# Twelve modulation tiles move from the third SwiGLU block into the attention block

## The chip, the cores and the metric

The kernel runs on the 8 cores of one Trainium2 chip, the same program on each; there is no exchange between them. The metric is the time of one execution on the device, in microseconds, of the slowest core. A core has TensorE (matmuls), VectorE, ScalarE, GpSimd and SyncE. In the profile they are PE (with PEld for its weight loads), DVE, ACT, POOL and SP. Each engine runs its own list of instructions in order and waits on semaphores for the others.

## The reference, cut to what matters

Two layers of a diffusion backbone. Each layer is SwiGLU block, token mixer, SwiGLU block; the mixer of the first layer is a gated recurrence, that of the second is attention. So there are four SwiGLU blocks and six sub-layers. Every sub-layer is modulated: a vector made from the condition gives a shift, a scale and a gate for each of the 1024 channels.

```
def modulation(cvec, w, b):
    m = jax.nn.silu(cvec) @ w + b                 # 1024 -> 9 * 1024, per layer
    return m.reshape(cvec.shape[0], N_SUB, 3, D_MODEL)

x = x + 0.5 * gate(m, 0) * swiglu(rmsnorm(x) * (1 + scale(m, 0)) + shift(m, 0))
x = x +       gate(m, 1) * mixer(...)
x = x + 0.5 * gate(m, 2) * swiglu(rmsnorm(x) * (1 + scale(m, 2)) + shift(m, 2))
```

The modulation depends on the condition alone, not on x. So its matmuls can stand anywhere ahead of the sub-layer that uses them.

## The kernel before, in words

A core works on 1024 tokens. The residual stream lies in SBUF as 8 tiles of 128 channels, in two halves of 512 tokens. Cores 0 and 1 hold a latent sequence each, the others hold context sequences.

**Modulation tiles.** The modulation weights of both layers are cut into 72 tiles of 128 x 2048, 36 per layer. In HBM a tile is float32; the load makes it bf16, 512 KB. Tiles 60 to 71 belong to the last sub-layer, the fourth SwiGLU block. A tile gives 2 x 128 outputs by 16 matmuls of one moving column (the condition), and VectorE adds the bias. `pe_mod` (line 477) does one tile in the next PSUM bank of the ring; `dve_mod` (line 1383) adds for one tile. `pe_mods` (line 493) does several tiles in one named bank, and `dve_mods` (line 1390) waits for the last of them and adds for all at once. `pe_mods` waits for the bank ahead of the first tile, and for its load ahead of each tile. The recurrence uses this second form.

**Weight slots.** All large weights go through 13 slots of SBUF (units), each of which holds one tile of any kind. The Python program plans every load in advance. `plan(key, last_use, among)` (line 384) gives a load the slot whose present content has the smallest last use, a tuple (stage, step, ...); of equals `min` takes the lowest number. It notes what the slot held before, and appends the load to a list:

```
def plan(key, last_use, among=range(NUNIT)):
    i = min(among, key=lambda u: until[u])
    slot_before[key] = holder[i]
    until[i], holder[i] = last_use, key
```

GpSimd (`pool_program`, line 1980) issues the loads in the order of this list. Ahead of each it waits until the last matmul that reads the slot's earlier content is done (`slot_done`). It cannot pass a load that waits. Around the edit the list runs: gate/up tiles of the third SwiGLU block (44 steps) mixed with modulation tiles, its eight down tiles (`dn`), six q/k/v tiles (`wq`: 4 and 5 give keys and values, 0 to 3 queries), two loads of cached values, four output tiles of attention (`wo`), and the gate/up tiles of the fourth block. Slots 9 to 12 are lent to the attention's own tiles, so `wq` is planned among slots 0 to 8 only.

**The third SwiGLU block** (`pe_ffn(2)`). Gate/up: 44 steps of 16 matmuls of 512 columns; behind steps 11, 14, 17, ... stand modulation tiles, two at a time (`mods_after`, line 406), 22 in all. Down projection: 2 x 8 groups of 22 matmuls; behind each of the first six stands one more (`mods_down`, line 416), together tiles 44 to 71. In the second half of the down projection `pe_front` (line 866) already makes keys, values and queries of the first half of the tokens.

**The attention block** (`pe_att`, `act_att`, `dve_att`). 96 items, eight groups G of 12; an item is 2 matmuls for scores (`qk`), an exponential on ScalarE, and 8 matmuls with values (`pv`). Scores use banks 0 to 3, two per item in turn; output sums use banks 4 to 6. The first group is written out by hand, since keys, values and queries of the second half of the tokens are still to be made: `pe_kv(4..7)` waits for VectorE's part of the normalised input (`h_own`), and `pe_turn_k(1, 0)`, which turns the keys of the second half, waits for VectorE's rotated keys. From item 8 on a loop runs: `qk` two items ahead, one small job between, `pv`. `wo` is read in groups 6 and 7 and behind them.

Of the kernel before, what the change touches and what calls it, by code (L numbers as in the profile page):

```python
# [28 lines left out]
NUNIT = 13  # L29
UNIT = FC * 128  # L30
TILE2K = 2048
EARLY = 5
# [39 lines left out]
def build_program():  # L72
# [43 lines left out]
    with stack:  # L116
# [267 lines left out]
# [4 lines that stand above are left out]
            slot_total[i] += 16  # L388
            slot_want[key] = (i, slot_total[i])
            loads.append(key)  # L390

        def lend(first, key, last_use):

            for i in range(first, NUNIT):
                until[i], holder[i] = last_use, key
# [3 lines left out]
                [(j, tt) for j in range(EARLY, FC) for tt in range(TT)]  # L399
        last_step = {j: k for k, (j, _) in enumerate(steps)}  # L400

        MOD_FFN = {0: (8, 11, 1), 2: (44, 22, 6)}

        MOD_AT_LRU = [20, 20, 26, 26, 32, 32, 38, 38, 44]

        def mods_after(f, k):

            if f not in MOD_FFN:
                return []
            m0, n, _ = MOD_FFN[f]  # L410
            each = 2 if n > 11 else 1
            i = (k - 2 * EARLY - 1) // 3
            at = k > 2 * EARLY and (k - 2 * EARLY - 1) % 3 == 0 and i < 11
            return [m0 + each * i + e for e in range(each)] if at else []

        def mods_down(f, do):
            if f not in MOD_FFN:
                return []
            m0, n, n2 = MOD_FFN[f]
            return [m0 + n + do] if do < n2 else []  # L420
# [37 lines left out]
        plan_ffn(2, 3)  # L458
        for n_ in (4, 5, 0, 1, 2, 3):
            plan(("wq", n_), (4, 5 if n_ < 4 else 1), range(NUNIT - 4))  # L460
        lend(NUNIT - 4, "att tiles", (4, 8))
        for q in range(4):
            plan(("wo", q), (4, 10))
# [65 lines left out]
        def pe_sumsq(s, tt, dc):  # L529

            if added(s, tt) and dc < N_ADDED:
                return
            b = (2 if s == N_ATT + 1 else 6) + tt
            first = dc == (N_ADDED if added(s, tt) else 0)
            if first:
                _, _, freed = banks.take(("ss", s, tt), freed=(rstd_at[s], 2 * tt + 1), fixed=b, counts=False)
                if freed:
                    PE.wait_ge(*freed)
                if s == 0 and tt == 0:
                    PE.wait_ge(ones_at, 1)  # L540
            i = tt * DC + dc
            if first and added(s, tt):
                PE.wait_ge(sq_added[s], (N_ADDED - 1) * (tt + 1))
                PE.matmul(ps[b][:], ones_b[:], sqb[:], start=True, stop=False)
            PE.wait_ge(squared[s], i + 1)
            PE.matmul(ps[b][:], ones_b[:], (sqx[dc - 4] if s == N_ATT + 1 and tt == 0 and dc >= 4 else sq[i % 4])[:],
                      start=(first and not added(s, tt)),
                      stop=(dc == DC - 1)).then_inc(sq_summed[s], 1)
# [339 lines left out]
        def pe_att():  # L888
# [28 lines left out]
                    slot_done[key] = [(full[b], n)]  # L917

            pe_sumsq(s, 1, 6)
            pe_sumsq(s, 1, 7)  # L920
            pe_turn_q(1)
            banks.skip.clear()
# [72 lines left out]
            pv(0)  # L995
            qk(3)
            pv(1)
            pe_kv(4, 0)
            pe_kv(5, 1)
            pv(2)  # L1000
# [7 lines left out]
            pv(4)  # L1008
            qk(7)
            pv(5)  # L1010
            pe_turn_k(1, 0)
            pv(6)
            qk(8)
# [737 lines left out]
        def dve_q_turned(tc):  # L1751
            p, s_full, n = whole(("qT", tc))
            DVE.wait_ge(s_full, n)
            DVE.tensor_copy(out=qT[:, :, tc * 128:(tc + 1) * 128],
                            in_=p.bitcast(BF16).rearrange("p (a c) -> p a c", a=NH)).then_inc(qT_at, 1)
# [58 lines left out]
        def dve_att():  # L1814
            s = N_ATT

            def times_rstd(dc):

                n = H_ATT.index(dc)
                if dc == 4:  # L1820
                    DVE.wait_ge(rope_at, 20)
                if dc >= 6:
                    DVE.wait_ge(h_own, dc - 5)
                DVE.wait_ge(x_new[s - 1], 8 + dc + 1)
                DVE.tensor_tensor(out=own[dc % 2], in0=xT[:, dc, half(1)], in1=rstd[:, half(1)],
                                  op=ALU.mult).then_inc(xn_at[s], 1)

            def apply_own(dc):
                DVE.wait_ge(xn_at[s], 8 + H_ATT.index(dc) + 1)
                DVE.wait_ge(coef_at[s], 2)  # L1830
                DVE.tensor_scalar(out=hT[:, dc, half(1)], in0=own[dc % 2], scalar1=coef[:, 0, dc:dc + 1],  # L1831
                                  scalar2=coef[:, 1, dc:dc + 1], op0=ALU.mult, op1=ALU.add).then_inc(h_own, 1)

            def o_scale(G):
                for bo in range(3):
                    w = 3 if bo < 2 else 2
                    p, s_full, n = whole(("o", G, bo))
                    p3 = p[:, 0:w * (HD + 1)].rearrange("p (a d) -> p a d", a=w)
                    if bo < 2:
                        DVE.wait_ge(s_full, n)  # L1840
                    else:
                        DVE.wait_ge(pv_done, KC * (G + 1))
                    if bo == 0 and G >= 2:
                        DVE.wait_ge(oT_at, G - 1)
                    DVE.wait_ge(o_at, 3 * G + bo)
                    DVE.reciprocal(out=rc[:, bo * 3:bo * 3 + w], in_=p3[:, :, HD:HD + 1].rearrange("p a d -> p (a d)"),
                                   ).then_inc(o_rec, 1)
                    DVE.wait_ge(o_rec, 3 * G + bo + 1)
                    DVE.tensor_tensor(out=osc[G % 2][:, bo * 3:bo * 3 + w, :], in0=p3[:, :, 0:HD],  # L1849
                                      in1=rc[:, bo * 3:bo * 3 + w].unsqueeze(2).broadcast_to([128, w, HD]),  # L1850
                                      op=ALU.mult).then_inc(o_at, 1)

            def o_turned(G):
                p, s_full, n = whole(("oT", G))
                DVE.wait_ge(s_full, n)
                g, sg_ = G % 2, G // 2
                DVE.tensor_copy(out=oT[:, g * 4:(g + 1) * 4, sg_ * SEG:(sg_ + 1) * SEG],
                                in_=p.bitcast(BF16).rearrange("p (a c) -> p a c", a=4)).then_inc(oT_at, 1)

            def new_x_and_square(do):  # L1860
                dve_resid(s, ("wo",), 0, do)
                DVE.wait_ge(x_new[s], do + 1)
                if do == 0:
                    wait_square_used(DVE, s, 15)
                DVE.tensor_tensor(out=(sq[do] if do < 4 else sqx[do - 4])[:], in0=xT[:, do, half(0)],
                                  in1=xT[:, do, half(0)], op=ALU.mult).then_inc(squared[s + 1], 1)


            dve_k_turned(0)
            dve_q_turned(0)  # L1870
            dve_q_turned(1)
            own = [w[:].rearrange("p a d -> p (a d)") for w in (qo, qs)]
            dve_xn(s, 1, 0)
            dve_xn(s, 1, 1)
            times_rstd(4)
            dve_xn(s, 1, 2)
            apply_own(4)
            dve_xn(s, 1, 3)
            times_rstd(5)
            times_rstd(6)  # L1880
            apply_own(5)
            times_rstd(7)
            apply_own(6)
            apply_own(7)
            DVE.wait_ge(h_own, 4)
            dve_q(2, 0)
            for p in range(2, 4):
                dve_k_sums(p)
                dve_k(2 * p)
                dve_k(2 * p + 1)  # L1890
            dve_k_turned(1)
            dve_q(2, 1)
            dve_q_turned(2)
            for G in range(1, 6):
                o_scale(G - 1)
                dve_q(G + 2, 0)
                o_turned(G - 1)
                dve_q(G + 2, 1)
                dve_q_turned(G + 2)
            dve_coef_g(s, 1.0)  # L1900
            dve_coef(s + 1)
            for G in range(6, 8):
                d0 = (G - 6) * 4
                o_scale(G - 1)
                new_x_and_square(d0)
                o_turned(G - 1)
                for do in range(d0 + 1, d0 + 4):
                    new_x_and_square(do)
            o_scale(7)
            o_turned(7)  # L1910
            for dc in range(DC):
                dve_xn(s + 1, 0, dc)
                if dc % 2 == 1:
                    dve_resid(s, ("wo",), 1, dc // 2)
            for do in range(4, DC):
                dve_resid(s, ("wo",), 1, do)
# [232 lines left out]
```

## Time and profile before

| | before |
|---|---|
| median of 3 runs | 1425.18 us (1423.87 to 1425.77) |
| the profiled execution | 1423.84 us |
| its span (slowest core, 7) | 1422.8 us |
| spans of the 8 cores | 1419.4 to 1422.8 us |
| granted TensorE clock, mean | 0.953 to 0.956 of full speed |
| TensorE busy | 1293.1 us, 91% |
| VectorE, ScalarE busy | 552.4 us, 547.3 us |
| loads of modulation tiles | 72 of 512 KB |

A span runs from the first to the last instruction of a core; the execution's own time is 1.0 us longer. All rows are of core 7, the slowest. Times in rows are microseconds from the span's start. In a timeline a row is a run of like instructions: start, length, engine, source line, tiles, count, and in brackets how long the engine stood idle before and for whom. A matmul's end is modelled: it lasts longer than the distance to the next, so distances are read from start to start. "PEclk" is the granted clock of TensorE as a share of full speed, "DMA share" the busy share of the core's 16 DMA engines.

### The profile page before, as it was taken

The page shows a single profiled execution, that of the slowest core. Times are in us where ns is not written, and L with a number is a line of the kernel's source. Part 1 is how long each engine was busy: PE and PEld are TensorE (multiplying, and loading weights), DVE is VectorE, ACT ScalarE, POOL GpSimd, SP SyncE. Part 2 cuts the span into 40 slices and gives each one's busy share as a digit, 9 for nine tenths or more (in the row PEclk, how much of TensorE's full clock was granted, in tenths as well). Part 3 has the DMA queues.
Part 4 walks back from the last instruction along what each step waited for, and adds up shares of the span by engine and source line. Part 5 has one row for each costly group of instructions (what it writes and reads, how often), then busy time and mean ns, then how long its engine had stood idle before and what let it go on. Part 6 is the DMA issues. An engine that isn't in the chain of part 4 may idle for free.

```text
span 1422.8 us, 21431 instructions; the slowest of 8 cores (1419.4 to 1422.8 us)
## 1 busy us (share of the span) xinstructions
PE 1293.1 (91%) x7696; PEld 641.2 (45%) x7696; DVE 552.4 (39%) x930; ACT 547.3 (38%) x721; POOL 119.9 (8%) x229
## 2 busy tenths in 40 slices
PE   3799999956667999999999999999799999999997
PEld 2444444422223444444444444455566644444444
DVE  2412122347887631212332222257655453211233
ACT  3711111358897631111341112143688754111122
POOL 2111100001111100000001111110000001000000
PEclk9799999978776999999999999999999999999999
DMA  8999770215778964651338998950200336463002
GB/s 187 168 170 165 136 122 15 38 30 78 111 116 141 173 112 82 109 93 30 60 59 133 162 164 133 170 100 23 60 2 2 61 60 111 82 104 60 1 15 104
DMA packets 41662, 133.14 MB, mean 94 GB/s; under 512 B 7704, under 2 KB 10960, under 8 KB 41432
## 3 DMA queue, kind: packets, MB, share of 16 engines
q0 software_dynamic: 33168, 119.81, 51.6%
q1 hardware_dynamic: 7664, 11.73, 2.6%
q8 instruction: 66, 1.08, 0.3%
q10 hardware_dynamic: 728, 0.23, 0.1%
q14 instruction: 36, 0.29, 0.1%
HBM read 245.22 MB, written 6.32 MB: 177 GB/s over the span
## 4 chain that ended last, share of the span: by engine, by line
PE 76%; ACT 11%; DVE 7%; issue 5%; ACTq 1%; DMA 1%; DVEq 0%
PE pss L571 40%; PE pss L606 20%; PE pss L957 3%; PE pss L815 2%; PE pss L982 2%; PE pss L913 2%; ACT s_hT L1098 2%; DVE s_xn L1450 1%; PE pss L700 1%; PE pss L488 1%; ACT s_ra L1223 1%; ACT s_ra L1217 1%; ACT s_tm L1228 1%; PE pss L713 1%; ACT s_tm L1226 1%
## 5 line engine op out<-in xcount | busy, mean ns | idle before, releaser
L571 PE MATMUL pss<-s_hT,s_unit 128*128 128x512 bf16 x2816 | 617.5, 381 | 7.7 <-ACT s_hT L1098 5.4
L571 PEld LDWEIGHTS pss<-s_hT,s_unit 128*128 128x128 bf16 x2816 | 274.5, 98 | 338.5 <-issue 15.4
L606 PE MATMUL pss<-s_act,s_unit 128*128 128x512 bf16 x1408 | 308.9, 379 | 0.0
L1565 DVE TENSOR_TENSOR s_act<-s_sg,pss 128x512 bf16<-128x512 f32 x176 | 120.5, 687 | 467.7 <-PE pss L571 435.8
L1164 ACT ACTIVATE s_sg<-pss 128x512 f32<-128x512 f32 x176 | 104.4, 596 | 454.1 <-PE pss L571 454.1
L606 PEld LDWEIGHTS pss<-s_act,s_unit 128*128 128x128 bf16 x1408 | 137.2, 98 | 161.8
L1080 ACT ACTIVATE s_sq<-s_xT 128x512 bf16<-128x512 f32 x104 | 63.8, 628 | 277.2 <-DVE s_xT L1467 270.4
L1467 DVE SCALAR_TENSOR_TENSOR s_xT<-pss,s_coefg,s_xT 128x512 f32<-128x512 f32 x96 | 70.8, 749 | 209.4 <-PE pss L606 185.6
L1304 ACT ACTIVATE s_PT<-pss,s_maskb 128x1024 bf16<-128x1024 f32 x96 | 103.3, 1113 | 27.4 <-PE pss L957 26.6
L1993 POOL DMA_DIRECT2D s_unit<-ffn_w_gu x88 | 46.8, 541 | 520.4 <-PE pss L571 206.1
L700 PE MATMUL pss<-s_hT,s_unit 128*128 128x512 bf16 x256 | 67.6, 429 | 8.9 <-ACT s_hT L1098 7.4
L1098 ACT ACTIVATE s_hT<-s_xn,s_coef 128x512 bf16<-128x512 f32 x84 | 63.8, 807 | 26.1 <-DVE s_xn L1450 26.1
L1450 DVE TENSOR_TENSOR s_xn<-s_xT,s_rstd 128x512 f32<-128x512 f32 x84 | 56.1, 689 | 40.0 <-ACT s_rstd L1090 30.2
L713 PE MATMUL pss<-s_xcb,s_gw 128*128 128x512 bf16 x64 | 28.0, 560 | 45.1 <-ACT s_xcb L1209 33.2
L982 PE MATMUL pss<-s_Vt,s_PT 128*128 128x129 bf16 x768 | 60.4, 222 | 0.6 <-DVE s_osc L1849 0.6
L1991 POOL DMA_DIRECT2D s_unit<-mod_w x72 | 38.6, 545 | 258.5 <-PE pss L700 111.4
L982 PEld LDWEIGHTS pss<-s_Vt,s_PT 128*128 128x128 bf16 x768 | 51.5, 99 | 18.1 <-issue 2.4
L700 PEld LDWEIGHTS pss<-s_hT,s_unit 128*128 128x128 bf16 x256 | 27.7, 109 | 49.9 <-issue 28.2
L815 PE MATMUL pss<-s_unit,s_hT 128*128 128x256 bf16 x384 | 45.9, 276 | 4.1 <-DVE s_hT L1831 2.4
L957 PE MATMUL pss<-s_qT,s_kT 128*128 128x512 bf16 x128 | 38.9, 389 | 6.9 <-ACT s_PT L1304 4.4
L815 PEld LDWEIGHTS pss<-s_unit,s_hT 128*128 128x128 bf16 x384 | 37.9, 99 | 13.3 <-issue 5.7
L749 PE MATMUL pss<-s_yT,s_unit 128*128 128x512 bf16 x128 | 33.2, 416 | 3.9 <-DMA s_unit<-lru_w_out 2.3
(176 smaller groups left out, 850.8 us busy)
## 6 DMA issues: line engine op xcount, KB each, us to landing
s_unit<-ffn_w_gu POOLq DMA_DIRECT2D x88, 512.0 KB, 9.7
s_unit<-mod_w POOLq DMA_DIRECT2D x72, 512.0 KB, 10.4
s_unit<-ffn_w_down POOLq DMA_DIRECT2D x32, 704.0 KB, 7.0
s_xtok<-xin SPq DMA_DIRECT2D x8, 512.0 KB, 11.4
s_unit<-lru_w_in POOLq DMA_DIRECT2D x16, 256.0 KB, 6.4
s_unit<-att_w_qkv POOLq DMA_DIRECT2D x6, 512.0 KB, 15.5
s_unit<-lru_w_out POOLq DMA_DIRECT2D x4, 512.0 KB, 8.5
s_unit<-att_w_o POOLq DMA_DIRECT2D x4, 512.0 KB, 6.3
```

Source lines behind the costliest of these rows:

```text
L571: mm = PE.matmul(ps[b][:], sv[:, dc, g, :], hT[:, dc, half(tt)], start=(dc == 0), stop=(dc == DC - 1))
L606: mm = PE.matmul(ps[b][:], sv[:, fc, :], act[tt][:, fc, :], start=(fc == 0), stop=(fc == FC - 1))
L700: mm = PE.matmul(ps[b - 1 + tt][:], sv[:, d2, :], hT[:, d2, half(tt)], start=(d2 == 0), stop=(d2 == DC - 1))
L815: mm = PE.matmul(ps[b][:, h2 * 256:(h2 + 1) * 256], hT[:, dc, tc * 128:(tc + 1) * 128], sv[:, dc, :], start=(dc == 0), stop=(dc == DC - 1))
L957: mm = PE.matmul(ps[b0 + j][:], key, qT[:, g * 4 + j * 2:g * 4 + j * 2 + 2, sg_ * SEG:(sg_ + 1) * SEG], start=True, stop=True)
L982: mm = PE.matmul(po, PT[i % 3][:, a * 128:(a + 1) * 128], Vt[:, kc, g, 0:HD + 1], start=(kc == 0 and a % 3 == 0), stop=(kc == KC - 1 and a ...
L1098: ACT.activation(out=hT[:, dc, half(tt)], in_=xn[i % 2][:], func=AF.Identity, bias=coef[:, 1, dc:dc + 1], scale=coef[:, 0, dc:dc + 1]).the ...
L1164: ACT.activation(out=sg[k % 4][:], in_=p[:], func=AF.Silu).then_inc(silu_at[f], 1)
L1304: ACT.activation(out=PT[i % 3][:], in_=ps_s[i % 2][:], func=AF.Exp, bias=mb[:, col:col + 1], scale=SCALE).then_inc(p_at, 1)
L1450: DVE.tensor_tensor(out=xn[i % 2][:], in0=xT[:, dc, half(tt)], in1=rstd[:, half(tt)], op=ALU.mult).then_inc(xn_at[s], 1)
L1467: DVE.scalar_tensor_tensor(out=xT[:, do, half(tt)], in0=p[:], scalar=coefg[:, do:do + 1], in1=xT[:, do, half(tt)], op0=ALU.mult, op1=ALU.a ...
L1565: DVE.tensor_tensor(out=act[tt][:, j, :], in0=sg[k % 4][:], in1=p[:], op=ALU.mult).then_inc(prod_at[f], 1)
```

## The change

Tiles 60 to 71 leave the third SwiGLU block: `mods_after` stops after eight places (16 tiles), and `mods_down` has none. They are planned behind the six `wq` loads, among slots 0 to 8, with last uses (4, 0), (4, 1/3) and (4, 2/3), ahead of the `wo` loads. TensorE works on them in three calls of `pe_mods`: 60 to 62 in bank 4 ahead of the last column sum (`pe_sumsq(s, 1, 7)`), 63 to 65 in bank 1 ahead of `pe_kv(4, 0)`, and 66 to 71 in bank 1 ahead of `pe_turn_k(1, 0)`. VectorE has three calls of `dve_mods` at places to match.

```
-        MOD_FFN = {0: (8, 11, 1), 2: (44, 22, 6)}
+        MOD_FFN = {0: (8, 11, 1), 2: (44, 16, 0)}
+        MOD_AT_ATT = [60, 63, 66, 72]
-            at = k > 2 * EARLY and (k - 2 * EARLY - 1) % 3 == 0 and i < 11
+            at = k > 2 * EARLY and (k - 2 * EARLY - 1) % 3 == 0 and i < n // each
         for n_ in (4, 5, 0, 1, 2, 3):
             plan(("wq", n_), (4, 5 if n_ < 4 else 1), range(NUNIT - 4))
+        for g in range(3):
+            for m in range(MOD_AT_ATT[g], MOD_AT_ATT[g + 1]):
+                plan(("mod", m), (4, g / 3), range(NUNIT - 4))
         lend(NUNIT - 4, "att tiles", (4, 8))
# pe_att
             pe_sumsq(s, 1, 6)
+            pe_mods(MOD_AT_ATT[0], MOD_AT_ATT[1], 4)
             pe_sumsq(s, 1, 7)
             pe_turn_q(1)
...
             pv(1)
+            pe_mods(MOD_AT_ATT[1], MOD_AT_ATT[2], 1)
             pe_kv(4, 0)
...
             pv(5)
+            pe_mods(MOD_AT_ATT[2], MOD_AT_ATT[3], 1)
             pe_turn_k(1, 0)
# dve_att
             dve_q_turned(0)
+            dve_mods(MOD_AT_ATT[0], MOD_AT_ATT[1])
             dve_q_turned(1)
...
             DVE.wait_ge(h_own, 4)
+            dve_mods(MOD_AT_ATT[1], MOD_AT_ATT[2])
             dve_q(2, 0)
...
+            dve_mods(MOD_AT_ATT[2], MOD_AT_ATT[3])
             dve_k_turned(1)
```

## Rows read from the trace of the kernel before

**Rows 1.** The page: the chain that ended last, by engine.

```profile
PE 76%; ACT 11%; DVE 7%; issue 5%; ACTq 1%; DMA 1%; DVEq 0%
```

**Rows 2.** Busy time by stretch; the header row names the columns.

```profile
core 7: us, PE busy (x) PEld busy (x) DVE busy (x) ACT busy (x) POOL busy (x), PEclk, DMA share, GB/s
...
850.00:900.00 50.00, 50.00 (x347) 24.37 (x346) 10.27 (x25) 10.00 (x15) 7.94 (x15) 1.00 0.88 140
...
1010.00:1014.90 4.90, 1.05 (x10) 0.66 (x10) 3.78 (x14) 2.96 (x6) 0.00 (x0) 0.87 1.00 166
1014.90:1020.50 5.60, 5.24 (x31) 3.29 (x32) 3.67 (x7) 1.99 (x4) 0.00 (x0) 0.51 0.60 175
...
1020.00:1150.00 130.00, 120.66 (x1180) 83.39 (x1179) 67.26 (x133) 102.59 (x117) 2.12 (x4) 1.00 0.10 18
```

**Rows 3.** Timeline of TensorE in the third SwiGLU block (L488 is a modulation tile).

```profile
868.67 0.94 PE L488 MATMUL pss<-s_scs,s_unit 128*128 128x1 bf16 x32
869.48 10.52 PE L571 MATMUL pss<-s_hT,s_unit 128*128 128x512 bf16 x48
...
907.73 0.54 PE L488 MATMUL pss<-s_scs,s_unit 128*128 128x1 bf16 x16
908.14 4.91 PE L606 MATMUL pss<-s_act,s_unit 128*128 128x512 bf16 x22
```

**Rows 4.** Timeline of TensorE at the start of the attention block.

```profile
987.60 0.38 PE L546 MATMUL pss<-s_sq,s_ones_b 128*128 128x512 bf16 x1 [1.83 <-ACT s_sq L1080]
...
990.97 2.97 PE L815 MATMUL pss<-s_unit,s_hT 128*128 128x256 bf16 x16
...
998.10 3.65 PE L815 MATMUL pss<-s_unit,s_hT 128*128 128x256 bf16 x32 [2.39 <-DVE s_hT L1831]
...
1006.42 1.91 PE L815 MATMUL pss<-s_unit,s_hT 128*128 128x256 bf16 x16
...
1010.28 0.59 PE L957 MATMUL pss<-s_qT,s_kT 128*128 128x512 bf16 x2 [0.63 <-ACT s_PT L1304]
...
1014.97 1.01 PE L862 MATMUL pss<-s_ident_b,s_knr 128*128 128x128 bf16 x8 [3.64 <-DVE s_knr L1784]
```

**Rows 5.** Timeline of ScalarE in the same stretch: exponentials of scores.

```profile
995.78 2.12 ACT L1304 ACTIVATE s_PT<-pss,s_maskb 128x1024 bf16<-128x1024 f32 x2
...
1008.91 1.11 ACT L1304 ACTIVATE s_PT<-pss,s_maskb 128x1024 bf16<-128x1024 f32 x1 [0.97 <-PE pss L957]
...
1010.45 1.11 ACT L1304 ACTIVATE s_PT<-pss,s_maskb 128x1024 bf16<-128x1024 f32 x1
```

**Rows 6.** Timeline of GpSimd: two issues of loads.

```profile
908.82 0.53 POOL L2001 DMA_DIRECT2D s_unit<-att_w_qkv  x1 [4.62 <-PE pss L488]
...
938.79 0.55 POOL L2005 DMA_DIRECT2D s_unit<-att_w_o  x1 [2.95 <-PE pss L606]
```

**Rows 7.** Landing times of loads, us from the issue: three at 1107.0, others by window.

```profile
s_unit<-ffn_w_gu POOLq DMA_DIRECT2D x1, 512.0 KB, 6.8
s_unit<-ffn_w_gu POOLq DMA_DIRECT2D x2, 512.0 KB, 8.3
s_unit<-ffn_w_gu POOLq DMA_DIRECT2D x2, 512.0 KB, 11.2
...
DMA to landing us min/median/max: 5.0/5.3/5.6
...
s_unit<-att_w_o POOLq DMA_DIRECT2D x1, 512.0 KB, 7.5
...
DMA to landing us min/median/max: 6.3/8.8/13.0
...
s_unit<-lru_w_out POOLq DMA_DIRECT2D x1, 512.0 KB, 6.8
```

**Rows 8.** Timelines of TensorE and GpSimd where TensorE waited for a load.

```profile
46.73 0.57 PE L488 MATMUL pss<-s_scs,s_unit 128*128 128x1 bf16 x16 [1.47 <-DMA s_unit<-mod_w]
...
449.90 1.59 POOL L2003 DMA_DIRECT2D s_unit<-lru_w_out  x3 [10.72 <-PE pss L505]
...
456.91 7.89 PE L749 MATMUL pss<-s_yT,s_unit 128*128 128x512 bf16 x28 [2.26 <-DMA s_unit<-lru_w_out]
```

More of the change, by code:

```diff
@@ L400, in build_program @@
         last_step = {j: k for k, (j, _) in enumerate(steps)}
-        MOD_FFN = {0: (8, 11, 1), 2: (44, 22, 6)}
+        MOD_FFN = {0: (8, 11, 1), 2: (44, 16, 0)}
         MOD_AT_LRU = [20, 20, 26, 26, 32, 32, 38, 38, 44]
+        MOD_AT_ATT = [60, 63, 66, 72]
         def mods_after(f, k):
@@ L412, in mods_after @@
             i = (k - 2 * EARLY - 1) // 3
-            at = k > 2 * EARLY and (k - 2 * EARLY - 1) % 3 == 0 and i < 11
+            at = k > 2 * EARLY and (k - 2 * EARLY - 1) % 3 == 0 and i < n // each
             return [m0 + each * i + e for e in range(each)] if at else []
@@ L460, in build_program @@
             plan(("wq", n_), (4, 5 if n_ < 4 else 1), range(NUNIT - 4))
+        for g in range(3):
+            for m in range(MOD_AT_ATT[g], MOD_AT_ATT[g + 1]):
+                plan(("mod", m), (4, g / 3), range(NUNIT - 4))
         lend(NUNIT - 4, "att tiles", (4, 8))
@@ L919, in pe_att @@
             pe_sumsq(s, 1, 6)
+            pe_mods(MOD_AT_ATT[0], MOD_AT_ATT[1], 4)
             pe_sumsq(s, 1, 7)
@@ L997, in pe_att @@
             pv(1)
+            pe_mods(MOD_AT_ATT[1], MOD_AT_ATT[2], 1)
             pe_kv(4, 0)
@@ L1010, in pe_att @@
             pv(5)
+            pe_mods(MOD_AT_ATT[2], MOD_AT_ATT[3], 1)
             pe_turn_k(1, 0)
@@ L1870, in dve_att @@
             dve_q_turned(0)
+            dve_mods(MOD_AT_ATT[0], MOD_AT_ATT[1])
             dve_q_turned(1)
@@ L1885, in dve_att @@
             DVE.wait_ge(h_own, 4)
+            dve_mods(MOD_AT_ATT[1], MOD_AT_ATT[2])
             dve_q(2, 0)
@@ L1890, in dve_att @@
                 dve_k(2 * p + 1)
+            dve_mods(MOD_AT_ATT[2], MOD_AT_ATT[3])
             dve_k_turned(1)
```

## The prediction

> **What bounds the kernel now.** I read the page first, then a table of stretches, then the timelines of TensorE, ScalarE and GpSimd around the two places of the edit, and last the landing times of loads. The page says that three quarters of the chain that ended last are TensorE's matmuls [rows 1]. An average hides that the two places are unlike, so the table of stretches comes next [rows 2]. In the third SwiGLU block TensorE is busy for all 50.00 us of 50.00: work taken away there is worth its full duration. In the first part of the attention block it is not: between 1010.0 and 1014.9 it works for 1.05 us of 4.90. The timeline names the holes [rows 4]: 1.83 us before the last column sum (waiting for ScalarE's square), 2.39 us before `pe_kv(4, 0)` (waiting for VectorE's `h_own`), 3.64 us before `pe_turn_k(1, 0)` (waiting for VectorE's rotated keys). The three new calls of `pe_mods` stand exactly ahead of these. So the matmuls would fit; what has to be asked is when their weights arrive.
>
> **What is removed.** A modulation tile is 16 matmuls of one column. In the dense stretch a pair of them moves the next SwiGLU matmul from 868.67 to 869.48, 0.81 us, and a single one from 907.73 to 908.14, 0.41 us [rows 3]. Twelve tiles leave: three pairs behind steps 35, 38 and 41 (2.43 us) and six singles in the down projection (2.46 us). TensorE is never idle there, so the block ends 4.9 us sooner. Twelve small VectorE adds become three; VectorE is far from full there, so that is worth nothing. The down and q/k/v loads move ahead in GpSimd's queue, and nothing waited for them.
>
> **Which slots the moved loads get.** This is the step that I rest the forecast on, and it is worked out from `plan` alone. When tile 60 is planned, the nine slots allowed hold wq 4 and 5 (last use (4, 1)), wq 0 to 3 ((4, 5)) and the down tiles 1, 2 and 3 of the block, in slots 8, 0 and 1 ((3, 2, 1) to (3, 2, 3)). The smallest last use is taken, and of equals the lowest slot. So 60, 61, 62 go to slots 8, 0, 1. They are now due (4, 0), still the smallest: 63, 64, 65 go to 0, 1, 8. Those are due (4, 1/3), below the (4, 1) of wq 4: 66, 67, 68 go to 0, 1, 8, due (4, 2/3). Then 69 takes slot 0, which stays the lowest of the equals, so 70 takes slot 0 and 71 takes slot 0 again. Each load waits until TensorE has read the tile before it in the slot. So 66, 69, 70 and 71 share one buffer, and all four are read in one call: three times TensorE must finish a tile, GpSimd issue a load, the load land, and TensorE go on. Behind that, in GpSimd's order, stand wo 0 to 3 and the loads of the fourth SwiGLU block. In the trace wo 0 was issued at 938.79 [rows 6], but it is read only in the last two of the eight groups of the attention loop, which begins after 1020; some 95 us later costs it nothing.
>
> **Group 1 (60 to 62): nothing.** Their loads wait for down tiles 1 to 3, as the first three wo loads did; the first of these was issued at 938.79 [rows 6], the third two down tiles and two pairs of `pe_kv` later, near 955, 30 us before group 1 is read. It is read from about 985.7, where the hole of 1.83 us begins (987.60 - 1.83 [rows 4]): 3 x 0.41 = 1.23 us, inside it. `pe_turn_q(1)` now has the same bank and waits for VectorE's add of some 0.2 us. Bounds 0 to 0.6; taken as 0, since group 2 waits for loads anyway.
>
> **Group 2 (63 to 65).** Its loads wait for group 1's reads, which end at 986.6 to 987.1 (61 first, then 62). From TensorE's last matmul of a tile to GpSimd's next issue the trace has 907.73 + 0.54 to 908.82, 0.55 us [rows 3, 6]; issues then follow each other by 0.5, so they start at 987.2, 987.7 and 988.2. Where loads are issued back to back, the first lands after 6.8 us, two have a mean of 8.3 (so the second 9.8), the second and third 11.2 (so the third 12.6) [rows 7]; a fourth ran behind these, so I take a little less, 12.2: it lands at 1000.4, is seen 0.2 us later (a load issued at 449.90 landed after 6.8, at 456.7, and its reader began at 456.91 [rows 7, 8]) and takes 0.57. TensorE is free at 1001.2 instead of 998.10: 3.1 us. `dve_mods` stands ahead of `dve_q(2, 0)` on VectorE, so q(2, 0), the sums of keys behind it and ScalarE's squares that wait for q move by the same amount, beside TensorE and not on top. TensorE also stands still longer here, about 5 us in pieces. After the hole of 3.64 us the granted clock was 0.51 of full speed, the lower of its two levels (1.2 of 2.4 GHz) nearly throughout [rows 2]. Sixteen q/k/v matmuls took 2.97 us at 990.97, shortly after the holes around 988, against 1.91 us at 1006.42, 1.06 more [rows 4]. I add one such loss, 1.0. Group 2 costs 4.1 us. Bounds: 0.1 if all loads were there (the bank is free when the exponential of 995.78 ends at 996.9 [rows 5], and 1.23 us from 997.0 ends at 998.2), and 6 if both pairs of `pe_kv` ran at the lower clock.
>
> The Trainium skill ("TensorE: Matmul & The Clock Gate", section "HAM oscillation") says that short bursts of matmuls with waits for DMA between them keep falling back to the low clock. By it I would price group 2 at the upper end, 2 us more than I do; the trace is divided, since the hole of 2.39 us before 998.10 was followed by 3.65 us for 32 matmuls [rows 4], full speed.
>
> **Group 3 (66 to 71).** In times of before, plus the shift of group 2: the bank is free when the exponential that starts at 1010.45 ends, 1011.56 [rows 5]; TensorE follows an exponential by 0.26 (1008.91 + 1.11 to 1010.28 [rows 4, 5]), so tile 66 starts at 1011.8 and ends at 1012.4. 67 and 68 are there and run while 69 is fetched. One round: 0.55 to the issue, the landing, 0.2 to TensorE, 0.57 for a tile (46.73, a tile that came after such a wait [rows 8]). Lone loads land after 5.0 to 5.6 us, 5.3 in the middle [rows 7], and I take 5.3, with 0.7 more once, since the DMA engines are full in 1010 to 1014.9 [rows 2], in part with the stores of keys and values, which stay, and a load issued at 1006.24 took 7.5 [rows 7]. A round is 6.6, three are 19.9, with the 0.7 they end at 1033.0, where `pe_turn_k(1, 0)` started at 1014.97: 18.0 us, of which the old hole of 3.64 is already taken off. Nothing on TensorE's queue can pass; ScalarE has no scores to work on; VectorE stands at `dve_mods` with `dve_k_turned(1)` behind it. Bounds: landings of 5.0 give 16.4, landings of 7.5 each 23.9.
>
> By the Trainium skill ("DMA: Bandwidth & Descriptors", section "Anatomy of one DMA") a load costs about 2.0 us plus its bytes over 436 GB/s; the 1.05 MB that a tile has in HBM would make 4.4 us, an estimate, 0.9 less per round, and the time 2.7 us lower. The trace's shortest is 5.0, so I stay with the rows.
>
> **The sum.** -4.9 + 4.1 + 18.0 = +17.2 us. The profiled execution took 1423.84 us (span 1422.8), the median of the runs is 1425.18, 1.34 above it. So 1441.0 for such an execution and 1442.4 us as the median. Ends: -4.9 + 0.1 + 16.4 = +11.6, 1436.8; -4.9 + 6 + 23.9 = +25.0, 1450.2.
>
> **Rivals.** *All is covered.* The holes of 1.83, 2.39 and 3.64 us hold the tiles' 1.23, 1.23 and 2.46 us, and only the saving is left: 1425.2 - 4.9 = 1420.3, faster. For it: TensorE's idle rows. It decides at tile 71: it must be read by 1015.0, so its load must be issued by 1015.0 - 0.57 - 0.2 - 5.3 = 1008.9, before group 3 is reached at all. With three slots for 69 to 71 in place of one that is still missed: loads at 1012.9 to 1014, the third landing 12.2 later, give -4.9 + 4.1 + 12 = +11, 1436. Only free slots would do, and `plan` gives none. Chance 0.04, of which 0.01 ends within the noise since group 2 alone eats the gain.
>
> *The delay is absorbed later.* From 1020 to 1150 TensorE is busy for 120.66 of 130.00 us [rows 2], 9.3 us idle. If all of that vanished, +17.2 - 9.3 = +7.9, 1433.1. Against it: those holes wait for ScalarE's exponentials of scores that TensorE itself has just made, so they move with it. Chance 0.06.
>
> *Longer rounds.* The loads of the third SwiGLU block land after 8.8 us in the middle [rows 7]. With that a round is 10.1, the three 30.4, ending at 1042.8: -4.9 + 4.1 + 27.8 = +27.0, 1452.2. Against it: those loads queue behind each other, these are alone. Chance 0.06.
>
> **How the numbers follow.** Forecast 0.84, rivals 0.04, 0.06, 0.06. About 0.2% (2.9 us) is what a measurement of this kernel can tell from no change. Faster 0.03, within 0.01, slower 0.96. The range 1434 to 1450 holds the forecast's ends but for its last tenths, and leaves out most of the rivals.
>
> **What would show it.** The third SwiGLU block ends 4.9 us sooner, with 44 steps and no single tiles between down tiles. Then lone groups of 16 one-column matmuls on TensorE after 1005, three of them each behind a wait for `mod_w` of 5 to 6 us, and GpSimd's issues of 69, 70 and 71 some 6.6 us apart. Group 2 shows a wait for `mod_w` before its third tile of about 3 us. wo is issued after all that. I am wrong if `pe_turn_k(1, 0)` starts less than 15 us later than before when the 4.9 us are taken off, or if the G loop behind it is shorter than before.

## The result and the profile after

The changed kernel takes 1441.39 us (median of 4, 1440.25 to 1442.28) against 1425.18 us of the kernel before: 1.0115 times as long, 95% interval 1.0095 to 1.0135, so 16.2 us slower. Forecast were 1442.4 us and +17.2. In some executions the cores of one die run at a lower granted clock and take some per cent longer; all medians and differences here and below leave these out.

The chain that ended last, by engine, has a new member. Where [rows 1] had 1% of DMA, the page of the changed kernel has 5%:

```profile
PE 74%; ACT 10%; DVE 6%; DMA 5%; issue 4%; POOL 0%; SPq 0%; DVEq 0%; ACTq 0%; POOLq 0%
```

Not all of that is the change's. Followed in order of time, this chain runs over two loads at the start of the kernel (12.20 us for `xin` at 4.67, 30.32 us for a SwiGLU tile at 21.77), where the chain of before went another way. Of the change are the four loads of modulation tiles, 11.39 + 8.57 + 5.08 + 5.12 = 30.2 us, 2.1%.

The slowest core is now core 1. Its timeline of TensorE at the start of the attention block answers to [rows 4] (L510 is `pe_mods`, L820 the q/k/v matmuls, L867 the turn of keys):

```profile
980.33 1.34 PE L510 MATMUL pss<-s_scs,s_unit 128*128 128x1 bf16 x48
982.35 0.38 PE L551 MATMUL pss<-s_sq,s_ones_b 128*128 128x512 bf16 x1 [0.68 <-ACT s_sq L1088]
982.95 0.61 PE L856 MATMUL pss<-s_ident_b,s_qr 128*128 128x128 bf16 x8 [0.22 <-DVE s_modv L1409]
...
992.01 0.95 PE L510 MATMUL pss<-s_scs,s_unit 128*128 128x1 bf16 x32 [1.85 <-ACT s_PT L1312]
994.38 0.56 PE L510 MATMUL pss<-s_scs,s_unit 128*128 128x1 bf16 x16 [1.42 <-DMA s_unit<-mod_w]
994.80 5.93 PE L820 MATMUL pss<-s_unit,s_hT 128*128 128x256 bf16 x32
...
1010.79 1.34 PE L510 MATMUL pss<-s_scs,s_unit 128*128 128x1 bf16 x48 [0.49 <-ACT s_PT L1312]
1020.58 0.56 PE L510 MATMUL pss<-s_scs,s_unit 128*128 128x1 bf16 x16 [8.45 <-DMA s_unit<-mod_w]
1026.89 0.57 PE L510 MATMUL pss<-s_scs,s_unit 128*128 128x1 bf16 x16 [5.75 <-DMA s_unit<-mod_w]
1033.25 0.57 PE L510 MATMUL pss<-s_scs,s_unit 128*128 128x1 bf16 x16 [5.79 <-DMA s_unit<-mod_w]
1033.68 1.01 PE L867 MATMUL pss<-s_ident_b,s_knr 128*128 128x128 bf16 x8
```

The first group lies in its hole: 0.68 of the 1.83 us is left. The second waits for its third load in this core and in four others; in cores 0, 4 and 6 it waits for no load. The third reads 66, 67, 68 at once and then, in every core, stands before 69, 70 and 71, each time for a load. GpSimd's timeline has the other side; beside [rows 6], its issues of these three are 9.8 and 6.3 us apart, and wo comes after them:

```profile
981.81 1.59 POOL L2002 DMA_DIRECT2D s_unit<-mod_w  x3 [31.91 <-PE pss L510]
...
1011.87 0.53 POOL L2002 DMA_DIRECT2D s_unit<-mod_w  x1 [15.86 <-PE pss L510]
1021.68 0.53 POOL L2002 DMA_DIRECT2D s_unit<-mod_w  x1 [9.28 <-PE pss L510]
1028.00 0.53 POOL L2002 DMA_DIRECT2D s_unit<-mod_w  x1 [5.79 <-PE pss L510]
1034.36 2.12 POOL L2016 DMA_DIRECT2D s_unit<-att_w_o  x4 [5.83 <-PE pss L510]
```

The chain of waits of the same core strings them together (start, length, what); this is how a round trip through one slot looks, load, tile, half a microsecond to the next issue, load:

```profile
1011.87 8.57 DMA s_unit<-mod_w
1020.44 0.14 issue
1020.58 0.58 PE pss L510 x16
...
1021.20 0.49 issue
1021.68 5.08 DMA s_unit<-mod_w
...
1028.00 5.12 DMA s_unit<-mod_w
1033.12 0.14 issue
1033.25 0.57 PE pss L510 x16
1033.82 0.88 PE pss L867 x8
```

And the table of stretches, beside [rows 2]: the SwiGLU block is still full, and 25 us in the attention block have 4.26 us of work.

```profile
850.00:900.00 50.00, 50.00 (x233) 22.70 (x232) 10.28 (x19) 10.00 (x15) 3.17 (x6) 1.00 0.77 126
994.80:1001.00 6.20, 6.20 (x46) 4.72 (x44) 3.50 (x7) 1.93 (x6) 0.53 (x1) 0.62 0.88 140
1009.00:1034.00 25.00, 4.26 (x110) 3.73 (x111) 3.86 (x15) 2.94 (x6) 1.59 (x3) 0.58 0.45 85
```

**A table by stage.** The time at which a core reaches a given place also holds what happened before it, so cores are compared by the length of stages. The marks are starts of matmuls of TensorE: the last of the second SwiGLU block's down projection, the last of the third block's, the first of `pe_turn_k(1, 0)`, the first of the fourth SwiGLU block. Each number is the median of the 8 cores of one profiled execution, in us; in brackets the lowest and the highest core. E1 to E6 are the experiments below.

| kernel | third SwiGLU block | to `pe_turn_k(1, 0)` | from there to the fourth SwiGLU block |
|---|---|---|---|
| before | 259.7 | 30.55 (30.3 to 31.9) | 158.2 (155.8 to 158.3) |
| changed | 254.9 | 52.1 (49.2 to 54.5) | 156.85 (155.6 to 157.3) |
| E1 three slots | 254.9 | 45.7 (43.2 to 47.8) | 157.05 (155.6 to 157.6) |
| E2 no more loads | 254.9 | 32.3 (31.8 to 33.0) | 155.9 (155.8 to 157.6) |
| E4 last three without loads | 254.9 | 34.05 (31.9 to 34.8) | 155.95 (155.6 to 157.8) |
| E3 tiles spread | 254.9 | 31.85 (30.7 to 32.1) | 159.05 (158.8 to 160.4) |
| E3 again | 254.9 | 31.8 (31.6 to 32.1) | 158.8 (158.7 to 160.1) |
| E5 end hole | 255.7 | 31.45 (31.3 to 31.6) | 155.95 (155.9 to 157.7) |
| E6 six tiles | 257.3 | 32.3 (32.2 to 33.1) | 156.0 (155.5 to 156.1) |

For the change that is -4.8, +21.55 and -1.35, together +15.4 beside +16.2 by the times of the runs; medians over cores leave out that the slowest core sets the time.

### The profile page after: what moved, and what is told of

Same layout as the page of the kernel before. It is cut to its first block, busy times and chain, and to the rows that moved or that the text cites. A ratio compares the mean times of both kernels' runs of the same rounds, so it can differ in the third digit from the quotient of the medians.

```text
span 1439.8 us, 21404 instructions; the slowest of 8 cores (1431.2 to 1439.8 us)
## 1 busy us (share of the span) xinstructions
PE 1291.6 (90%) x7696; PEld 641.6 (45%) x7696; DVE 552.0 (38%) x921; ACT 547.1 (38%) x721; POOL 119.9 (8%) x229
## 4 chain that ended last, share of the span: by engine, by line
PE 74%; ACT 10%; DVE 6%; DMA 5%; issue 4%; POOL 0%; SPq 0%; DVEq 0%; ACTq 0%; POOLq 0%
PE pss L576 40%; PE pss L611 20%; PE pss L820 3%; PE pss L963 3%; DMA s_unit<-ffn_w_gu 2%; DMA s_unit<-mod_w 2%; PE pss L988 2%; PE pss L918 2%; ACT s_hT L1106 2%; DVE s_xn L1458 1%; PE pss L705 1%; ACT s_ra L1231 1%; DMA s_xtok<-xin 1%; PE pss L718 1%; ACT s_tm L1236 1%
## 5 line engine op out<-in xcount | busy, mean ns | idle before, releaser
L820 PE MATMUL pss<-s_unit,s_hT 128*128 128x256 bf16 x384 | 47.1, 281 | 1.6 <-ACT s_hT L1106 1.5
L820 PEld LDWEIGHTS pss<-s_unit,s_hT 128*128 128x128 bf16 x384 | 38.4, 101 | 10.9 <-issue 2.5
L510 PE MATMUL pss<-s_scs,s_unit 128*128 128x1 bf16 x576 | 16.2, 164 | 24.0 <-DMA s_unit<-mod_w 21.4
```

The lines of the kernel that those rows point to most:

```text
L820: mm = PE.matmul(ps[b][:, h2 * 256:(h2 + 1) * 256], hT[:, dc, tc * 128:(tc + 1) * 128], sv[:, dc, :], start=(dc == 0), stop=(dc == DC - 1))
```

## The experiments

Theory: loads, not matmuls, cost the time, most of it three loads that follow one another through one slot. Rivals: the matmuls or their banks cost it in this place; the second group costs nothing by itself; the first rival of the prediction, that all lies in holes. E1 to E4 ran on one chip beside the kernel before (median 1426.49), E5, E6 and E3 again on another beside it (median 1423.29). The expected times of E1 to E4 start from 1425.5 for the kernel before, those of E5 and E6 from 1426.5; so beside each time the difference from its own neighbour is given, and the stages of the table above.

**E1, three slots.** The last uses get the tile's number, so equals no longer fall to the same slot; 69 gets slot 8, 70 slot 0, 71 slot 1.

```
-                plan(("mod", m), (4, g / 3), range(NUNIT - 4))
+                plan(("mod", m), (4, g / 3, m), range(NUNIT - 4))
```

> Tiles 69, 70, 71 get slots 0, 1, 8 in place of slot 0 three times; nothing else differs from the changed kernel. Theory (the loads follow one another through one slot): one wait for three loads in a row in place of three waits for one each. The third of three landed 11.4 us after its issue in the changed kernel's second group; with the issue some 1.6 us after tile 66 is read, and 0.8 for the last tile, tile 71 ends about 14 us after tile 66 instead of 20.7 (core 7) to 22.9 (core 1). So 6.5 to 9 us less than 1441.4: 1434 us, between 1432 and 1436. Rival (TensorE's matmuls in this place, or the waits for banks, are what costs): still 1441.

Measured 1435.24 us, 1.0057 times before (1.0043 to 1.0071), 8.7 us above it: some 7 of the change's 16 us are gone with a plan alone, at the same matmuls in the same places. In the timeline of TensorE of its slowest core, 0, the second and third wait shrink to 2.96, since GpSimd issues the three loads in a row (1013.35, 1.59 us for three):

```profile
1012.27 1.34 PE L510 MATMUL pss<-s_scs,s_unit 128*128 128x1 bf16 x48 [0.49 <-ACT s_PT L1312]
1020.79 0.57 PE L510 MATMUL pss<-s_scs,s_unit 128*128 128x1 bf16 x16 [7.18 <-DMA s_unit<-mod_w]
1024.32 0.57 PE L510 MATMUL pss<-s_scs,s_unit 128*128 128x1 bf16 x16 [2.96 <-DMA s_unit<-mod_w]
1027.85 0.56 PE L510 MATMUL pss<-s_scs,s_unit 128*128 128x1 bf16 x16 [2.96 <-DMA s_unit<-mod_w]
```

So the rival that puts the time on matmuls or banks falls. What is left in the third group is that three loads in a row still come too late. By stages that is 45.7 - 34.05 = 11.65 us (E1 less E4, below, where these three have no loads); the prediction had priced this case, three slots in place of one, at 12. So the shared slot costs 6.4 us, and the late start of the loads the larger part.

**E2, no more loads.** Tiles 63 to 71 are read from the slots of 60 to 62; nine tiles of the modulation are computed from other weights.

```
-            for m in range(MOD_AT_ATT[g], MOD_AT_ATT[g + 1]):
+            for m in range(MOD_AT_ATT[g], min(MOD_AT_ATT[g + 1], 63)):
...
+        def weights_of(idx):
+            return 60 + idx % 3 if idx >= 63 else idx
...
-                slot, s_in, want = slot_view(("mod", idx))
+                slot, s_in, want = slot_view(("mod", weights_of(idx)))
```

> Tiles 63 to 71 have no loads: their matmuls, at the same places and with the same banks, read the weights of tiles 60 to 62 once more, so nine tiles of the modulation are computed from other weights. Theory (loads, not matmuls, cost the time): the holes hold the matmuls, and the saving of 4.9 us in the third SwiGLU block is left, less 0.1 to 0.7 for waits for banks: 1420.6 to 1421.5 us against 1425.5 before. Rival (the matmuls or the banks cost it): over 1430.

Measured 1420.61 us, 0.996 times before (0.9947 to 0.9974), 5.9 us faster, 1 us more than the 4.0 to 4.9 that were expected. By stages it is -4.8 + 1.75 - 2.3 = -5.35: the first two groups still cost something, and the last stage, from which nothing was expected, gives more back. So the first rival's mechanism is real, once the loads cost nothing. The hole ahead of the turn of keys holds all six tiles of the third group with 0.59 us to spare (core 1, its slowest):

```profile
1010.60 2.57 PE L513 MATMUL pss<-s_scs,s_unit 128*128 128x1 bf16 x96 [1.11 <-ACT s_PT L1315]
1013.76 1.01 PE L870 MATMUL pss<-s_ident_b,s_knr 128*128 128x128 bf16 x8 [0.59 <-DVE s_knr L1795]
```

**E4, last three without loads.** As E2, from tile 69 on (the plan of loads ends at 68), with the weights of 66 to 68. This keeps the second group's loads.

```
+            return idx - 3 if idx >= 69 else idx
```

> Tiles 69 to 71 alone have no loads: they read the weights of 66 to 68 once more, so three tiles of the modulation are computed from other weights. Theory: the third group's 18 us and more are gone, the second group's 4.1 us stay (1 us of it for the lower clock): 1425.5 - 4.9 + 4.1 = 1424.7 us, between 1423 and 1426.5. Rival one (the sixth of a kind of tiles in this place costs as such): 1435 and more. Rival two (the second group costs nothing by itself): 1420.6, as with no loads at all.

Measured 1423.31 us, 0.9977 times before (0.9968 to 0.9986), 3.2 us faster: the second group's cost is less than the saving. By stages, changed less E4 is the chain of three loads: 52.1 - 34.05 = 18.05 us. E4 less E2 is what the second group's loads cost: 34.05 - 32.3 = 1.75 us. E2 less before, 32.3 - 30.55 = 1.75 us, is what the first two groups cost without waiting for a load. The second group's wait, in core 5, the slowest:

```profile
993.94 0.94 PE L513 MATMUL pss<-s_scs,s_unit 128*128 128x1 bf16 x32 [0.41 <-ACT s_PT L1315]
996.62 0.54 PE L513 MATMUL pss<-s_scs,s_unit 128*128 128x1 bf16 x16 [1.74 <-DMA s_unit<-mod_w]
997.08 3.65 PE L823 MATMUL pss<-s_unit,s_hT 128*128 128x256 bf16 x32
```

Rival two, that this group costs nothing, had 1420.6, 4.9 below its base, the theory 1424.7, 0.8 below. The difference of 3.2 lies between them, outside the theory's range of 2.5 below its base to 1.0 above. The stages say why: they add up to -4.8 + 3.5 - 2.25 = -3.55, where the theory had -4.9 + 4.1 + 0. The second group, with the first, does cost most of what the theory had for it; what it lacked is the shorter last stage.

**E3, tiles spread.** All twelve leave the SwiGLU block, and no load is late: three in the first hole, three ahead of the turn of keys, six in the loop, two at a time.

```
+        MOD_IN_LOOP = {1: (66, 68), 2: (68, 70), 3: (70, 72)}
...
+            for G, (m0, m1) in MOD_IN_LOOP.items():
+                between[G, 11] = lambda m0=m0, m1=m1: pe_mods(m0, m1, 7)
```

> Same twelve tiles out of the third SwiGLU block, but 60 to 62 in bank 5 at the first place, 63 to 65 ahead of pe_turn_k(1, 0), none ahead of pe_kv(4, 0), and 66 to 71 two at a time behind item 11 of groups 1, 2 and 3 of the attention loop, in bank 7, all with a slot free long before. Theory: no load is late; the first six tiles lie in holes, the last six cost between nothing and 6 x 0.41 = 2.5 us as far as the loop has idle TensorE time. So 1425.5 - 4.9 + 0 to 2.5: 1420.6 to 1423.1, most likely 1421.8. Rival (the loop has no room, and bank 7, which the queries of the next group also use, adds about 1 us at each of three places): 1425 to 1427.

Measured 1423.01 us, 0.9976 times before (0.9966 to 0.9986): 3.5 us faster, inside the 2.4 to 4.9 below the base that the theory allowed. A second time, on another chip:

> The kernel with the tiles spread once more, beside the two others on the same chip: 1423.4 again, between 1422.2 and 1424.5. By the stage table its third block ends 4.8 us sooner and the loop behind the turn of keys is 2.5 us longer than without tiles in it.

Measured 1419.90 us, 0.9975 times before (0.9964 to 0.9986). The time of 1423.4 that was expected did not come back, since there the kernel before takes less too; the ratio did. The last stage is 158.8 to 159.05 us long, against 155.9 in E2, which has no tiles in the loop: 2.9 to 3.1 us. Not all of that is the tiles'. From the turn of keys to the last matmul with values alone it is 138.6 or 138.7 us, in E6, below, which has no tiles there either, 136.2: 2.4 to 2.5 us for six tiles, their 6 x 0.41 = 2.5 in full. TensorE had no time to spare at that item, as a row of core 3 shows, where a pair follows almost without idle time:

```profile
1056.36 0.59 PE L969 MATMUL pss<-s_qT,s_kTc 128*128 128x512 bf16 x2
1057.11 0.94 PE L514 MATMUL pss<-s_scs,s_unit 128*128 128x1 bf16 x32 [0.16 <-issue]
1057.91 0.61 PE L994 MATMUL pss<-s_Vt,s_PT 128*128 128x129 bf16 x8
```

**E6, six tiles.** If the loop gives nothing back, its six tiles may as well stay where they were. Only the six single ones leave, for the two holes.

```
-        MOD_FFN = {0: (8, 11, 1), 2: (44, 16, 0)}
+        MOD_FFN = {0: (8, 11, 1), 2: (44, 22, 0)}
-        MOD_AT_ATT = [60, 63, 66, 72]
+        MOD_AT_ATT = [66, 69, 72]
```

> Six tiles only: the six single ones of the down projection leave (22 stay behind the steps), 66 to 68 go to the first place in bank 5, 69 to 71 ahead of pe_turn_k(1, 0). Nothing is added to the loop. Theory (a tile in the loop costs its 0.41 us in full, as much as in the SwiGLU block): this comes out like the run with the tiles spread, since that run's other six tiles saved 2.4 us in the SwiGLU block and cost as much in the loop: -2.5 + 0 to 1.3, 1424.0 to 1425.3, within 1 us of the spread kernel. Rival (the loop hides tiles): 2.4 us slower than the spread kernel.

Measured 1420.44 us, 0.9978 times before (0.9968 to 0.9988), 2.8 us faster and 0.5 us above E3 beside it, within their intervals the same. So a tile costs in the loop about what it cost in the SwiGLU block. By stages it is -2.4 + 1.75 - 2.2 = -2.85, where -2.5 + 0 to 1.3 was expected: that the total comes near is luck, as two misses cancel but for a little. One of them shows in the first group, which here does not lie in its hole; it waits for its bank until VectorE has copied the turned keys out (core 6, the slowest):

```profile
982.93 1.34 PE L510 MATMUL pss<-s_scs,s_unit 128*128 128x1 bf16 x48 [1.75 <-DVE s_kT L1797]
```

In E5, whose first group starts at once, the stage to the turn of keys is 0.85 us shorter.

**E5, end hole.** The best version that came out. Two tiles stay in the SwiGLU block, six go to the two holes, and the four gate tiles, which are not needed before the last down projection, to a hole at the end of the attention block.

```
+        for m in range(MOD_AT_ATT[2], MOD_AT_ATT[3]):
+            plan(("mod", m), (4, 9, m), range(NUNIT - 4))
...
+            pe_mods(MOD_AT_ATT[2], MOD_AT_ATT[3], 0)
             turn_o(7)
```

> Ten tiles (62 to 71) leave the third SwiGLU block: 62 to 64 in bank 5 at the first place, 65 to 67 ahead of pe_turn_k(1, 0), and the four gate tiles 68 to 71, which only the last down projection needs, in bank 0 ahead of the last turn of the attention's output, where TensorE stands still for 1.57 and then 0.94 us. All loads have a slot free long before. Theory: two pairs and six single tiles less, 2 x 0.81 + 6 x 0.41 = 4.1 us saved; nothing is added in the holes but what the lower clock takes at the first places (1.3 us in the run with the tiles spread); and if TensorE's clock no longer falls after the last hole, 1.7 us more are saved in cores where it fell. So 1426.5 - 4.1 + 1.3 = 1423.7 without, 1422.0 with the clock: 1421 to 1424. Rival (the hole sets no clock, and four tiles make the last turn of outputs late): 1425 and more.

Measured 1418.42 us, 0.9963 times before (0.9948 to 0.9978): 4.9 us faster than before (by stages -4.0 + 0.9 - 2.25 = -5.35). Beside E3 (0.9964 to 0.9986) it is lower, but the intervals overlap. The four tiles fill the hole without a rest; the row of core 1 shows it, and in that core the matmuls behind the second hole still run at the lower clock, 7.03 us for 24:

```profile
1148.02 1.74 PE L512 MATMUL pss<-s_scs,s_unit 128*128 128x1 bf16 x64
1149.75 0.61 PE L905 MATMUL pss<-s_ident_b,s_osc 128*128 128x128 bf16 x8
1151.30 7.03 PE L920 MATMUL pss<-s_hT,s_unit 128*128 128x512 bf16 x24 [0.94 <-DVE s_hT L1867]
```

Only this core of E5 lost that time. That does not show that the filled hole held the clock: E3 has no tile there, and three of its cores lost it in either run; E6 has none either, and none of its cores did. In its slowest core, core 6, the same 0.94 us of idle time is followed by 5.34 us for 23 of them:

```profile
1151.53 0.61 PE L903 MATMUL pss<-s_ident_b,s_osc 128*128 128x128 bf16 x8 [1.21 <-DVE s_osc L1856]
1153.08 5.34 PE L918 MATMUL pss<-s_hT,s_unit 128*128 128x512 bf16 x23 [0.94 <-DVE s_hT L1864]
```

So the part of E5's expectation on the clock is neither shown nor refuted.

## Why the prediction came out as it did

**The SwiGLU block, -4.9.** Measured -4.8 in every core (259.7 to 254.9).

**The slots.** The plan worked out is what ran: GpSimd waits for 66 before 69, for 69 before 70, for 70 before 71. E1 takes the shared slot away, and 6.4 of the chain's 18 us go; E4 takes its loads away, and all 18 go.

**The third group, 18.0.** Measured 18.05 as changed less E4. The sum agrees better than its parts. The two later rounds took 6.3 and 6.4 us in core 1, start to start (1020.58 to 1026.89 to 1033.25), where I had 6.6; their loads landed after 4.9 to 6.1 us in the eight cores, 5.2 in the middle, where I had 5.3. The first was underestimated: its load landed after 5.8 to 8.6 us, 7.0 in the middle, where I had 5.3 + 0.7. From tile 66 to the turn of keys it is 21.7 us in the middle of the eight cores, where I had 1033.0 - 1011.8 = 21.2. What the first load shared the DMA engines with was not tested.

**The second group, 4.1: the step that was mis-sized.** As a whole it is 3.5 (E4 less before), together with the first group. Of the 3.0 that I had for the wait for loads 1.75 are there (E4 less E2): I let the third load land 12.2 us after its issue, and it took 10.2 to 12.1, 11.4 in core 1 (the chain's row for it is below), and three of eight cores did not wait for it at all.

```profile
982.85 11.39 DMA s_unit<-mod_w
```

The other 1.75 come without any load (E2), where I had 0.1 for the bank and 1.0 for the clock. The traces show two parts of it, counted from the last matmul of the third block's down projection. The bank came free later: I had the group start 12.5 us behind that mark (997.0), and in E2 it starts after 12.8 to 13.6, so that `pe_kv(4, 0)` starts 0.9 us later than before by the medians. And VectorE loses more than TensorE: `dve_mods` waits for the group's last tile, and only then comes `dve_q(2, 0)`. It starts 0.42 us behind `pe_kv(4, 0)` in core 0 of E2 (996.73), where before it was 0.09 behind (998.10):

```profile
995.52 1.34 PE L513 MATMUL pss<-s_scs,s_unit 128*128 128x1 bf16 x48 [0.43 <-ACT s_PT L1315]
996.97 0.16 DVE L1412 TENSOR_TENSOR s_modv<-pss,s_cpack 128x6 f32<-128x6 f32 x1 [1.00 <-PE pss L513]
997.15 0.69 DVE L1743 TENSOR_REDUCE s_ssqq<-s_qsq 128x4 f32<-128x512 f32 x1
...
998.19 0.69 DVE L1732 TENSOR_REDUCE s_ssqq<-s_qsq 128x4 f32<-128x512 f32 x1 [0.24 <-DVE s_hT L1831]
```

(The last row is core 7 of the kernel before.) The turn of keys waits for VectorE, and follows `pe_kv(4, 0)` by 17.5 us in E2 and by 16.9 before, in the five cores of either that run these 32 matmuls at the higher clock. So what I called "beside TensorE and not on top" was in part on top. In core 1 of the changed kernel the clock alone costs more than 1.75, 5.93 us for 32 matmuls against 3.65, and in core 7, nothing; three cores of the kernel before lose time there too, so it is not all the change's.

By the Trainium skill ("TensorE: Matmul & The Clock Gate", section "HAM oscillation") the second group should have stood at the upper end. Core 1 with a granted clock of 0.62 in 994.80 to 1001.00 agrees with it, core 7 with 3.65 us for 32 matmuls behind a like wait does not. By the Trainium skill ("DMA: Bandwidth & Descriptors", section "Anatomy of one DMA") a lone load would take 4.4 us, an estimate. The trace has 5.08 and 5.12 in core 1, so the rows were the better source.

**Behind it, 0 expected, -1.35 measured.** The prediction had the attention loop move as it stands, and named a shorter loop as a sign against it. This sign came: from the turn of keys to the last matmul with values it is 135.4 us in the middle of the eight cores, before 136.4, in steps of at most 0.3 us at several items. In E2, which has no such delay to take back, it is 135.8; so most of it is not the delay being absorbed, and the rival that took 9.3 us back is far off. Where it comes from is open. The rest is the lower clock behind the last hole of the attention block. In the kernel before seven of eight cores lose 1.7 us there (7.03 us for 24 matmuls in core 0, 5.34 in core 1, whose stage is 155.8 long), in the changed kernel three lose nothing and five lose 1.4 to 1.7 us, in E6 none.

**The sum.** +17.2 forecast, +16.2 measured. By stages it is +15.4, 1.8 less than forecast: the second group was 0.6 too dear, the last stage gave 1.35 that was not in the sum, the saving was 0.1 smaller, and the third group agreed. One thing the prediction did not have: each core meets other landing times, so the stage to the turn of keys lasts 49.2 to 54.5 us, depending on the core, where it was 30.3 to 31.9, and the slowest core counts.

## What to carry to other kernels

Before work is moved into a hole, ask where its operands lie while they wait: here the matmuls fitted all but 1.75 us, and most of the time went to three loads that could not start before tiles of the same call had been read. A rule for ties had put all three into one buffer, which cost 6.4 of their 18 us; a tie in a planner's cost deserves a look at what it does three times in a row. A loop that is 93% busy has holes at certain items only; the six tiles that were put at another item cost their full time.

## What the runs showed of the hardware

A load of 512 KB with no other weight load under way landed 4.9 to 6.1 us after its issue (tiles 70 and 71 in the eight cores of the changed kernel). Three in a row from one queue were seen 3.5 us apart in core 0 of E1 (1020.79, 1024.32, 1027.85) and landed 2.4 to 4.0 us apart in its eight cores, so each further one costs less than a lone one. Tiles of one column hardly feel the clock: a single one among full work ran 0.54 us [rows 3], and in 1009 to 1034 of the changed kernel, at a granted clock of 0.58 on average, each took 0.56 or 0.57. And TensorE's clock behind one and the same hole differs between cores of one execution, at 1.7 us apiece; what decides it is open.
